# Sums of query and key squares as two fp32r products, and weight scaling placed after the squares

## The edit

The square of a q or k block is formed twice on ScalarE, once in fp32 and once rounded to fp32r; GpSimd forms the difference, and TensorE sums both parts with ones in fp32r, four matmuls in all. The rounded square is kept in the memory of the block's output tile, so it waits for that tile's store. The scaling of a weight pair moves from the end of an even step to the next odd step, behind the square and ahead of the split that needs it. In an earlier stage one semaphore is merged into another (`cg_scaled` into `gate_step`).

```diff
-        tile = [sb(f"tile{s}", [P, T]) for s in range(2)]
+        with nc.sbuf_tensor("h_tile_rounded", [P, 2 * T], F32R) as tile_rounded:
+            pass
+        both_tiles = sb("tile", [P, 2 * T])
+        tile, sq_high = ([t[:, s * T:(s + 1) * T] for s in range(2)] for t in (both_tiles, tile_rounded))
+        sq_low = [m.WORK_ROUNDED[:, (2 + s) * T:(3 + s) * T] for s in range(2)]
...
+            for n in range(N):
+                if normed(n):
+                    s = n % 2
+                    pool.wait_ge(sq_ready, 2 * norms_before(n) + 2)
+                    pool.tensor_tensor(sq_low[s], r[s][:, :], sq_high[s].bitcast(F32), ALU.subtract).then_inc(sq_split, 1)
             pool.wait_ge(tile_ready, 3 * KT)
...
                     act.activation(r[s][:, :], plain[s][:, :], ACT.Square).then_inc(sq_ready, 1)
+                    after(act, scratch_out[s], 16 * kept_in_slot(n))
+                    after(act, turned, turns_before(n - 1))
+                    act.activation(sq_high[s], plain[s][:, :], ACT.Square).then_inc(sq_ready, 1)
...
                 if n >= 1:
                     square(n - 1)
-                if n == 1:
-                    scale_pair(1)
+                if n % 2 and n + 1 < N:
+                    scale_pair((n + 1) // 2)
                 if n + 1 < N:
                     split_hi(n + 1)
...
-                if n and n % 2 == 0 and n + 2 < N:
-                    scale_pair(n // 2 + 1)
...
+            dve.tensor_copy(m.ONES_ROUNDED[:, :], m.ONES[:, :])
...
-                    pe.wait_ge(sq_ready, norms_before(n) + 1)
-                    for g in range(G):
-                        last = pe.matmul(psum[n % 2][:, g, 0:GT], m.ONES[:, :], r[n % 2][:, g * GT:(g + 1) * GT],
-                                         start=True, stop=True)
+                    pe.wait_ge(sq_split, norms_before(n) + 1)
+                    for part in (sq_high[n % 2], sq_low[n % 2]):
+                        for g in range(G):
+                            last = pe.matmul(psum[n % 2][:, g, 0:GT], m.ONES_ROUNDED[:, :], part[:, g * GT:(g + 1) * GT],
+                                             start=(part is sq_high[n % 2]), stop=(part is sq_low[n % 2]), skip_group_check=True)
                     last.then_inc(summed, 1)
```

More of the change, by code:

```diff
@@ L142, in memory @@
     m.ONES = sb("ones", [P, P])
+    m.ONES_ROUNDED = sb("ones_rounded", [P, P], F32R)
     m.EPSC = sb("eps", [P, 1])
@@ L172 @@
 LAST_RIGHT = [(1, 0), (0, 0), (0, 1), (0, 2), (1, 2), (0, 3), (1, 3)]
-GATES = 3
+GATES = 4
 OPENS = (0, 1, 5)
@@ L278, in seven_products @@
         act_took, dve_took = sem("act_took"), sem("dve_took")
-        cg_scaled, us_step, u_ready = sem("cg_scaled"), sem("us_step"), sem("u_ready")
+        us_step, u_ready = sem("us_step"), sem("u_ready")
         lu_ready, lr_ready, lr_out = sem("lu_ready"), sem("lr_ready"), sem("lr_out")
@@ L394, in _ @@
             pool.wait_ge(gate_step, GATES * EDGE)
-            pool.wait_ge(cg_scaled, EDGE)
             pool.wait_ge(y_ready, EDGE + 3)
@@ L565, in conv_extras @@
                 if part == 3 and mm == 1:
-                    act.wait_ge(gate_step, GATES * i + 1)
+                    act.wait_ge(gate_step, GATES * i + 2)
                     act.activation(b1, b2, ACT.Silu).then_inc(act_gate, 1)
@@ L823, in make_u @@
                 h4, c4 = halves(b1), halves(cg)
-                dve.wait_ge(cg_scaled, i + 1)
+                dve.wait_ge(gate_step, GATES * i + 1)
                 dve.tensor_tensor(up[:, :, 2:2 + SEQ].rearrange("p b (g t) -> p b g t", g=G), h4[:, :, :, 0:GP], c4[:, :, :, 0:GP],
@@ L858, in make_y @@
             def make_y(i):
-                dve.wait_ge(gate_step, GATES * i + 3)
+                dve.wait_ge(gate_step, GATES * i + 4)
                 dve.tensor_tensor(b2, b2, cg, ALU.mult).then_inc(y_ready, 1)
@@ L919, in conv_extras @@
                     dve.wait_ge(norm_step, 3)
-                    scaled(cg, rs2).then_inc(cg_scaled, 1)
+                    scaled(cg, rs2).then_inc(gate_step, 1)
                 if part == 2:
@@ L938, in conv_extras @@
                     if mm == 3:
-                        dve.wait_ge(gate_step, GATES * i + 2)
+                        dve.wait_ge(gate_step, GATES * i + 3)
                         scaled(cg, rs).then_inc(gate_step, 1)
@@ L1375, in project_and_score @@
         block_done, evacuated = sem("block_done"), sem("evacuated")
-        sq_ready, summed, r_step, tile_ready = sem("sq_ready"), sem("summed"), sem("r_step"), sem("tile_ready")
+        sq_ready, sq_split, summed, r_step, tile_ready = sem("sq_ready"), sem("sq_split"), sem("summed"), sem("r_step"), sem("tile_ready")
         turned, rows_ready, granted, dve_step = sem("turned"), sem("rows_ready"), m.granted, sem("dve_step")
```

## The program it belongs to

```python
def rms_norm(x, g):
    xf = x.astype(jnp.float32)
    y = xf * lax.rsqrt(jnp.mean(xf * xf, axis=-1, keepdims=True) + EPS)
    return (y * g.astype(jnp.float32)).astype(x.dtype)

k, v = jnp.split(rms_norm(x, norm_kv) @ w_kv, [QK_DIM], axis=-1)
k = rope(rms_norm(k.reshape(B, T, N_HEADS, 2, HEAD_DIM), k_norm), pos)
q, z = jnp.split(rms_norm(x, norm_g) @ w_in, [QK_DIM], axis=-1)
q = rope(rms_norm(q.reshape(B, T, N_HEADS, 2, HEAD_DIM), q_norm), pos)
```

## Where the time went without the edit

| | |
|---|---|
| median of 3 runs | 2429.08 us (2425.07 to 2432.25) |
| profiled execution, its own time | 2431.18 us, span 2429.4 us |
| busy shares PE, DVE, ACT, POOL | 96%, 69%, 51%, 4% |
| PE busy from 950 to 1880 us (930 us) | 923.25 us |
| granted PE clock in that stretch | 0.99 to 1.00 |
| sums of squares, L1754, 947 to 1670 us | x128, 36.2 us busy |
| one square, L1548 (ACT) | 651 ns |
| one split of high weights, L1513 (ACT) | 1900 ns |
| one table load for Ln or Exp, L112 and L116 (ACT) | 1283 ns |

### Profiler output for the unedited kernel

The page is one execution under the profiler, slowest core; times in us unless marked ns, Lnnn a source line. Parts: engine busy times, 40 slices in busy tenths (PEclk is TensorE's granted clock), DMA queues, the critical chain, the costliest instruction groups (busy, mean ns, idle before and its releaser), DMA issues.

```text
span 2429.4 us, 49387 instructions
## 1 busy us (share of the span) xinstructions
PE 2342.1 (96%) x20006; PEld 2041.6 (84%) x20006; DVE 1687.6 (69%) x1984; ACT 1240.2 (51%) x2236; POOL 109.0 (4%) x69
## 2 busy tenths in 40 slices
PE   5999999999998999999999999999999989899998
PEld 4999999999998999999998999999999733355554
DVE  6888788878876884555898978787667667533311
ACT  5544444444443446777555477776655346421111
POOL 3000000000000111000000000000000022200000
PEclk9999999999998999999999999999999999999999
DMA  6243444344348666235577777887889899999998
GB/s 198 87 133 105 137 129 124 103 134 130 104 145 314 211 204 220 87 104 183 197 263 252 248 280 242 302 269 267 280 301 321 309 381 422 369 371 383 383 406 302
DMA packets 383174, 571.01 MB, mean 235 GB/s; under 512 B 19513, under 2 KB 304690, under 8 KB 363698
## 3 DMA queue, kind: packets, MB, share of 16 engines
q1 hardware_dynamic: 305858, 461.55, 55.0%
q10 hardware_dynamic: 76960, 106.03, 12.1%
q0 software_dynamic: 128, 0.26, 0.0%
HBM read 508.24 MB, written 59.54 MB: 234 GB/s over the span
## 4 chain that ended last, share of the span: by engine, by line
PE 82%; DVE 6%; DMA 5%; ACT 3%; issue 2%; SPq 0%; ACTq 0%; DVEq 0%
PE psum L1085 22%; PE psum L1738 18%; PE psum L1089 11%; PE psum L1746 8%; PE psum L2444 8%; PE psum L1789 4%; PE psum L2523 4%; DMA left<-in_w_out_a_dram 2%; PE psum L2502 1%; DVE h_keys_turned L1680 1%; PE psum L1754 1%; PE psum L2483 1%; DMA w_raw<-in_w_in_b_dram 1%; ACT w_raw L1501 1%; PE psum L1768 1%
## 5 line engine op out<-in xcount | busy, mean ns | idle before, releaser
L1738 PE MATMUL psum<-x_hi,w_hi 128*128 128x272 f32 x2048 | 434.4, 293 | 4.3 <-DVE x_lo L993 2.9
L1738 PE MATMUL psum<-x_lo,w_hi 128*128 128x272 f32 x2048 | 425.9, 289 | 0.0
L456 ACT ACTIVATE left_rounded<-left 128x1024 fp32r<-128x1024 f32 x280 | 295.1, 1055 | 192.0 <-PE psum L1089 174.5
L1085 PE MATMUL psum<-right_a_rounded,left_rounded 128*128 128x272 f32 x2560 | 352.3, 290 | 8.8 <-DVE right_a_rounded L779 4.6
L771 DVE TENSOR_TENSOR left_rounded<-left,left_rounded 128x1024 fp32r<-128x1024 f32 x280 | 345.5, 1237 | 20.8 <-ACT left_rounded L456 20.4
L1085 PEld LDWEIGHTS psum<-right_a_rounded,left_rounded 128*128 128x128 f32 x2560 | 335.2, 190 | 10.0 <-issue 8.2
L1738 PEld LDWEIGHTS psum<-x_hi,w_hi 128*128 128x128 f32 x2048 | 322.0, 189 | 21.6 <-issue 21.1
L1738 PEld LDWEIGHTS psum<-x_lo,w_hi 128*128 128x128 f32 x2048 | 322.1, 189 | 0.0
L1680 DVE STREAM_TRANSPOSE h_keys_turned<-h_ring 128x1024 f32<-128x1024 f32 x256 | 300.0, 1215 | 19.7 <-PE psum L1789 10.7
L1746 PE MATMUL psum<-x_hi,w_lo 128*128 128x272 f32 x2048 | 286.1, 295 | 0.0
L1746 PEld LDWEIGHTS psum<-x_hi,w_lo 128*128 128x128 f32 x2048 | 265.9, 189 | 8.5 <-issue 4.9
(11 more groups left out here) (253 smaller groups left out, 2738.0 us busy)
## 6 DMA issues: line engine op xcount, KB each, us to landing
h_ring<-in_cache_k_dram SPq DMA_DIRECT2D x256, 512.0 KB, 6.4
ring<-in_cache_v_dram SPq DMA_DIRECT2D x128, 1024.0 KB, 7.9
left<-in_w_in_a_dram SPq DMA_DIRECT2D x128, 512.0 KB, 4.0
w_raw<-in_w_kv_dram SPq DMA_DIRECT2D x16, 2048.0 KB, 12.8
w_raw<-in_w_in_b_dram SPq DMA_DIRECT2D x15, 2048.0 KB, 9.6
left<-in_w_out_a_dram SPq DMA_DIRECT2D x32, 512.0 KB, 5.8
wo_raw<-in_w_out_b_dram SPq DMA_DIRECT2D x32, 512.0 KB, 8.6
ring<-in_w_out_b_dram SPq DMA_DIRECT2D x16, 1024.0 KB, 7.3
```

The source lines that it names most:

```text
L456: act.activation(arena.left_high(q), arena.left(LEFT[mm], n), ACT.Copy).then_inc(hi_ready, 1)
L1085: pe.matmul(to, wh[:, k * P:(k + 1) * P], arena.right(RIGHT[mm], low)[:, k * GT:(k + 1) * GT], start=(mm in OPENS and k == 0 and low == 0) ...
L1738: pe.matmul(psum[n % 2][:, g, 0:GT], m.WH[n % 2][:, k * P:(k + 1) * P], x[:, k * T + g * GT:k * T + (g + 1) * GT], start=(k == 0 and x is ...
```

## On the chip

About level: a run takes 0.31% more time than it did.

The kernel after the change takes 2437.38 us (median of 20 runs, 2433.77 to 2447.03), the kernel before 2431.11 us (median of 20, 2425.07 to 2438.03). The ratio is 1.0031, with a 95% interval of 1.0023 to 1.0038: slower by 6.3 us, outside the range of 2417 to 2432 us.

The account below looks back on a forecast made before the run. TensorE was taken to bound the stage from 950 to 1880 us; 6.7 us gained on the sums, less about 1.5 us lost in odd steps, gave an expected gain of 5 us: 2424 us, range 2417 to 2432.

Parts of the forecast that it names:

- TensorE bounds this stage: From 950 to 1880 us TensorE is busy 923 of 930 us: work off its queue is saved, its waits are lost.
- The gain of 6.7 us, from 0.21 us a block: TensorE's sums of squares: 0.72 us in fp32 becomes 0.51 in fp32r, over 32 q and k blocks.
- the difference of the squares that GpSimd forms: Ahead of each sum: a subtraction of about 1.4 us, normally fitting in the some 7 us between evacuation and sum.
- an odd step has no room: ScalarE's odd step, scaling included, ends its Ln near 1140.9 us, about when TensorE's next step needs it; before, 1138.19.
- an odd step loses only some tenths, 1.5 us in all: Moved scaling on ScalarE: some tenths of a microsecond per odd step, about 1.5 us over 16 odd q and k steps.
- the other side: Late Ln or squares in most odd steps, store waits in even ones: about 2440 us; chance of slower 0.16.
- a slow store would cost 0.5 to 1 us: Rounded square waiting for slow tile stores in even steps, part of 32 waits of 0.5 to 1 us outweighing the gain.

## Looking back

### Why the prediction was wrong

**The main cause.** The change puts a wait for a tile's store to DRAM in front of 6.5 us of weight scaling on ScalarE, in the odd steps, where ScalarE has no time to spare. The rounded square shares its memory with the output tile, so it may not start before the tile's store has landed. ScalarE does its work in program order: behind the square stand the scaling, the split that gives the next high weights, and the Ln that TensorE's next step waits for. With only that wait taken away (the rounded square in a buffer of its own) the kernel took 2427.6 us and not 2437.4, against 2431.0 before. With only that wait added to a kernel that has the moved scaling but the old squares, the time rose from 2432.6 to 2438.9 us. With the scaling back at the end of the even step and the wait still in the code, the kernel took 2421.6 us, as the stores had landed before ScalarE came to the squares.

| kernel | median us | ratio to before, 95% interval |
|---|---|---|
| before | 2431.0 to 2431.1; 2430.4 beside the last row | |
| squares in two parts alone | 2421.61 | 0.9949 to 0.9974 |
| scaling moved alone | 2432.64 | 1.0000 to 1.0018 |
| both: the change | 2437.38 | 1.0023 to 1.0038 |
| both, rounded square in its own memory | 2427.61 | 0.9980 to 0.9998 |
| scaling moved, and the store's wait, old squares | 2438.85 | 1.0028 to 1.0052 |

**That TensorE bounds this stage: right.** What its queue lost was gained where nothing made it wait: with the squares alone a q step took 12.54 or 12.59 us and not 12.97, and the whole kernel 9.4 us less.

**The gain of 6.7 us, from 0.21 us a block: mis-sized, it is 0.42 us a block.** The prediction measured from the first record of an fp32 sum to the first matmul behind it, 0.72 us. But the matmul behind it starts early on the record and then holds up the rest. In the timeline of the kernel before, one q step:

```profile
1071.49 1.08 PE L1754 MATMUL psum<-work,ones 128*128 128x272 f32 x4
1072.20 4.37 PE L1746 MATMUL psum<-x_hi,w_lo 128*128 128x272 f32 x32
1076.40 0.41 PE L1738 MATMUL psum<-x_hi,w_hi 128*128 128x272 f32 x2
```

And with the squares alone changed:

```profile
1080.53 0.41 PE L1768 MATMUL psum<-h_tile_rounded,ones_rounded 128*128 128x272 f32 x2
1080.78 0.41 PE L1768 MATMUL psum<-work_rounded,ones_rounded 128*128 128x272 f32 x2
1081.02 4.16 PE L1759 MATMUL psum<-x_hi,w_lo 128*128 128x272 f32 x32
1085.02 0.41 PE L1751 MATMUL psum<-x_hi,w_hi 128*128 128x272 f32 x2
```

From the sum's first record to the next step's first matmul it is 4.91 us before (1071.49 to 1076.40) and 4.49 us after (1080.53 to 1085.02), 0.42 us less, of which the sum shows 0.22 and the same 32 matmuls behind it the other 0.20 (4.20 us against 4.00). The prediction missed that half. It also took the start of a weight load for the end of those 32 matmuls, 0.12 us before the next step's first matmul, so that they seemed to take 4.08 us. Over 32 blocks 0.42 us make some 13 us, an estimate, of which 9.4 arrived with the squares alone. In that kernel's trace TensorE waited 1.1 us in each of two odd k steps for the difference of the squares that GpSimd forms, which the prediction had thought to fit; the rest is not accounted for. The Trainium skill's "FP8 and Floating Point Precision" (TensorE Precision Notes) says that a true FP32 matmul makes four passes through the array. The trace comes near that if the part that shows behind the sum is counted in: two fp32 matmuls took 0.71 + 0.20 us, four fp32r ones 0.49, so one fp32 matmul is worth 3.7 of fp32r.

**That an odd step has no room: right, and read off the rows to a tenth.** The prediction added squares, scaling, split, table load and Ln in an odd step and came out at the very time at which TensorE needs that Ln. With nothing late, that is what the trace shows: in the kernel whose rounded square has its own memory, the Ln ended at 1139.37 us and TensorE's next step began at 1139.51. An odd q step then lost 0.2 us against the squares alone (12.74 for 12.54).

**That an odd step loses only some tenths, 1.5 us in all: this is the step that failed.** Its sum for an odd step was squares, scaling, split, table load and Ln, with both squares one behind the other at the end of the evacuation. The diff has a wait between them, for the tile's store, and the sum gave it nothing. The prediction saw it, but placed it in the even steps, in the sentence on how the time might end on the other side, and left it out of the odd steps' sum. In an even step no scaling stands behind it: there the waits came to 11.3 us, and steps with waits of 0.3 to 3.2 us took 12.64 to 12.67 us, as without them (12.63). In an odd step of q that had no slack, a store that took 7.8 us to land made the Ln 3.2 us later than without the wait. TensorE stood for 3.27 us, and its granted clock fell from the level of 2.4 GHz to that of 1.2 GHz, 0.51 on average from 1139 to 1146 us. By step lengths (from the first matmul of one step to that of the next) that one step and the one behind it took 15.97 and 15.15 us, against 12.97 each before and 12.74 and 12.63 without the wait. Later, where cached keys are scored, the same delay goes through VectorE: a store 1.66 us late held the scaling, then the split, then the low weights, and the key transposes behind them on VectorE, and TensorE's scores waited for those (the idle time ahead of the scores is 2.07 us, and 0.34 without the wait). In all, what moving the scaling gave back is 15.8 us (2437.4 - 2421.6), where 1.5 was allowed; 9.8 of it is the store's wait.

**That the other side would be about 2440 us.** The prediction got there with 32 waits of 0.5 to 1 us, the Ln late in most odd steps and the square waiting in the even ones. The measured 2437.4 us is near that number, by another road: few odd steps waited, the worst of them for 3.1 us, with a fall of the clock behind it. That the numbers meet is luck.

**That a slow store would cost 0.5 to 1 us.** The median from issue to landing of the q tiles' stores is 2.5 us in the trace of the change, and at that the wait in the odd step would have cost nothing: the store issued at 1121.38 would have landed before the squares began at 1125.41. The late one could be read from the trace of the kernel before, where the store of the same block took 8.2 us and nothing waited for it:

```profile
L1519 ACTq DMA_DIRECT2D q_scratch<-h_tile x1: 367/367/367, 1125.3 to 1125.3; - x1
...
DMA to landing us min/median/max: 8.2/8.2/8.2
```

From 1125.25 these 8.2 us reach to 1133.5, 4.3 us behind the end of the evacuation at which the prediction's sum let the squares begin. The late store was issued while key pages were on their way and a weight pair was about to land. The windows of the kernel after, a stretch with the loads and one without (length of the stretch, then PE, PEld, DVE, ACT and POOL busy us, granted clock, DMA share, GB/s; the share counts a packet where it starts, so it can pass 1):

```profile
1121.00:1129.00 8.00, 8.00 (x66) 8.00 (x65) 4.29 (x8) 2.95 (x4) 0.00 (x0) 1.00 1.03 402
1095.00:1103.00 8.00, 8.00 (x66) 8.00 (x65) 4.24 (x6) 5.66 (x10) 1.36 (x1) 1.00 0.13 46
```

The late store of 256 KB was under way while the DMA engines were busy all the time at 402 GB/s. That the loads are what delayed it is argued from this; no run moved them.

**What is left open.** Of the 15.8 us, 6.0 are left when the store's wait is gone (2427.6 - 2421.6), four times the 1.5 that was allowed: the new squares and the moved scaling together gain 3.4 us and not the 7.8 that they add up to one by one. The step lengths of one profiled execution of each kernel show where most of it lies: against the squares alone, the odd steps of the whole change without the wait are longer by 1.3 us in q, 1.4 in k and 1.9 in z. The z steps stood in no term of the prediction, which counted odd steps of q and k; the scaling moves there too, and most odd z steps took 0.2 to 0.5 us longer. In the odd k steps the second square lies in front of the scaling. There TensorE waited 3.3 us for turned keys, in five steps, where it waited for none with the squares or the scaling alone. That this accounts for all the rest was not tried.

### What to carry to other kernels

A buffer that shares its memory with something that is being stored makes an engine wait for DRAM: count that wait where the engine stands in its order, with everything that the engine must do behind it, and with the longest landing in the trace, not the median. Two changes that are harmless one by one can cost when the second moves long work behind the first one's wait, so sum the order of an in-order engine anew, waits included, for every kind of step. When an fp32 matmul is replaced, measure from its first record to the end of the matmuls behind it.

### What the runs showed of the hardware

The last of the four records of an fp32 sum hardly delays the start of the matmul behind it, but the matmul after that starts 0.33 us later and not 0.13: 0.20 us of an fp32 matmul's time shows in the rows of its successor.

TensorE's clock fell with one stall and not with another. Around the stall of 3.27 us that ended at 1140.42 the granted clock was 0.51 from 1139 to 1146 us, the level of 1.2 GHz. In the run with the store's wait and the old squares TensorE stood for 2.16 us at the same place, the granted clock stayed at 1.00, and the step behind it took 13.05 us, against 12.97 before. The length of the stall alone does not tell the two apart: after one of 2.20 us in a k step of the change, ended at 1462.88, the granted clock was 0.51 from 1463.4 to 1466.9.

GpSimd's subtraction slows VectorE. In the timeline of the kernel after, three like instructions of VectorE, the second beside the subtraction:

```profile
1090.00 0.71 DVE L1676 TENSOR_TENSOR work<-work 32x544 f32<-32x544 f32 x1
1090.19 1.76 POOL L1491 TENSOR_TENSOR work_rounded<-work,h_tile_rounded 128x544 fp32r<-128x544 f32 x1 [12.96 <-ACT h_tile_rounded L1560]
1090.75 1.78 DVE L1677 TENSOR_TENSOR h_tile<-h_tile,work 32x544 f32<-32x544 f32 x1
1092.56 0.71 DVE L1678 TENSOR_TENSOR h_tile<-h_tile,work 32x544 f32<-32x544 f32 x1
```

The one beside it took 1.78 us and not 0.71, and the subtraction 1.76 us where its median is 1.37. In the kernel before, all 32 instructions like the slow one took 0.71 to 0.72 us. The Trainium skill's "GPSIMD Engine Reference" (Specifications) lists GpSimd's SBUF interfaces as shared with VectorE, with contention for VectorE instructions that have two SBUF inputs; the trace agrees. Here it cost nothing that the trace shows: TensorE did not wait in this step.
